# Four choices of 32 tokens per gather, and four column strips of the array for the weighted expert rows

### What does this kernel compute?

```
def peer(h, w_q, sub_k1, sub_k2, u_tab, v_tab):
    ...
        qh = (xb @ w_q).reshape(PEER_BLOCK, PEER_HEADS, 2, PEER_DK // 2)
        s1 = jnp.einsum('thd,hkd->thk', qh[:, :, 0], sub_k1).astype(jnp.float32)
        s2 = jnp.einsum('thd,hkd->thk', qh[:, :, 1], sub_k2).astype(jnp.float32)
        v1, i1 = lax.top_k(s1, PEER_TOPK)
        v2, i2 = lax.top_k(s2, PEER_TOPK)
        ...
        sc, pos = lax.top_k(cand, PEER_TOPK)
        eid = jnp.take_along_axis(cid, pos, axis=-1)
        g = jax.nn.softmax(sc, axis=-1)
        act = jax.nn.gelu(jnp.einsum('thed,td->the', u_tab[eid], xb).astype(jnp.float32), approximate=False)
        return jnp.einsum('the,thed->td', (g * act).astype(xb.dtype), v_tab[eid])
```

### Which lines change?

The 128 partitions of a gather now hold four choices of 32 tokens: partition 32k + i belongs to token i of strip j, choice k of four. So slot j of the ring serves strip j % 4. The dot product reads `hrep[:, j % 4]`, in which the 32 rows of h that belong to the strip stand four times; these copies are made by PE and ACT for every tile (`copies`). The weights' matrix is 128x32 (four blocks of 32x32 diagonals) and its matmul writes 32 partitions of `expert_sum`. PE waits for two diagonals and works two strips alternately. Numbers and gates of the choices are turned into the new order by small matmuls and two DVE copies (`pickc`). `h` holds two tiles instead of four, some stages wait for copies of h, and `post_norm` works on `expert_sum` in place.

```diff
+STRIPS = 4
+SW = P // STRIPS
...
-    walk = mod_pairs(0, (0, 1)) + [("norm", 0, 0)] + mod_pairs(0, (2, 3)) + [("msum", 0, 3)] + mixer0(0) + picks(0)[:2] + [("begin", 0, 0)]
+    walk = mod_pairs(0, (0, 1)) + [("norm", 0, 0)] + mod_pairs(0, (2, 3)) + [("msum", 0, 3)] + mixer0(0) + [copies(0)] + picks(0)[:3] + [("begin", 0, 0)]
...
             if stop % GPT == 0:
+                if stop // GPT not in (4, 6):
+                    out.append(copies(stop // GPT))
                 out.append(("close", stop // GPT - 1, 0))
...
-                    for j in range(RING):
-                        pe.wait_ge(diag_ready, q * RING + j + 1)
+                    for j in range(0, RING, 2):
+                        pe.wait_ge(diag_ready, q * RING + j + 2)
                         for c in range(2):
-                            mm = pe.matmul(expert_sum[:, c * 512:(c + 1) * 512], diag[:, j % NDIAG, :],
-                                           ring[:, j, D + c * 512:D + (c + 1) * 512],
-                                           start=(first and j == 0), stop=(last and j == RING - 1))
-                        mm.then_inc(slots_free, 1)
+                            for i in (j, j + 1):
+                                lo = SW * (i % STRIPS)
+                                mm = pe.matmul(expert_sum[lo:lo + SW, c * 512:(c + 1) * 512], diag[:, i, :],
+                                               ring[:, i, D + c * 512:D + (c + 1) * 512],
+                                               start=(first and i < STRIPS), stop=(last and i >= RING - STRIPS), skip_group_check=True)
+                                if c == 1:
+                                    mm.then_inc(slots_free, 1)
...
+            def copies(st):
+
+                p = st[2]
+                for j in range(STRIPS):
+                    for c in range(2):
+                        n = J[st] + 2 * j + c
+                        open_bank(n)
+                        for k in range(STRIPS):
+                            mm = pe.matmul(bank(n)[SW * k:SW * (k + 1), :], ident[:, SW * j:SW * (j + 1)], h[:, p % 2, c * 512:(c + 1) * 512],
+                                           start=True, stop=True, skip_group_check=True)
+                        mm.then_inc(bank_full[n % NB], 1)
...
-                            act.wait_ge(slots_free, q * RING + j + k + 1 + RING - NDIAG)
-                            act.activation(diag[:, (j + k) % NDIAG, :], ident, ACT.Copy, scale=wexp[:, b + k:b + k + 1]).then_inc(diag_ready, 1)
+                            act.wait_ge(slots_free, q * RING + j + k + 1)
+                            act.activation(diag[:, j + k, :], block_id, ACT.Copy, scale=wexp[:, b + k:b + k + 1]).then_inc(diag_ready, 1)
...
+            def copies(st):
+                for j in range(STRIPS):
+                    for c in range(2):
+                        copy_out(J[st] + 2 * j + c, hrep[:, j, c * 512:(c + 1) * 512], bank(J[st] + 2 * j + c)[:, :])
...
+                job_done(dve, n)
+                for k, dst in enumerate((eid, gates)):
+                    ins = dve.tensor_copy(dst[:, lo:lo + E // 2].rearrange("p (m j) -> p m j", j=STRIPS),
+                                          bank(n)[:, 0:E].rearrange("p (j e m) -> p e m j", j=STRIPS, e=2)[:, k])
+                    chains(ins) if k == 0 else do(ins)
...
-                        dve.tensor_tensor_reduce(out=r, in0=r, in1=h[:, t, :], scale=1.0, scalar=0.0, op0=ALU.mult,
+                        if first and j < STRIPS:
+                            job_drained(dve, first[0] + 2 * j + 1)
+                        dve.tensor_tensor_reduce(out=r, in0=r, in1=hrep[:, j % STRIPS, :], scale=1.0, scalar=0.0, op0=ALU.mult,
                                                  op1=ALU.add, accum_out=dots[:, b:b + 1]).then_inc(dots_ready, 1)
```

More of the change, by code:

```diff
@@ L105, in picks, with copies @@
     def picks(t):
-        return [(f"pick{x}{half}", t // 4, t) for half in range(2) for x in "ab"]
-    walk = mod_pairs(0, (0, 1)) + [("norm", 0, 0)] + mod_pairs(0, (2, 3)) + [("msum", 0, 3)] + mixer0(0) + picks(0)[:2] + [("begin", 0, 0)]
+        return [(f"pick{x}{half}", t // 4, t) for half in range(2) for x in "abc"]
+    def copies(p):
+        return ("copies", p // 4, p)
+    walk = mod_pairs(0, (0, 1)) + [("norm", 0, 0)] + mod_pairs(0, (2, 3)) + [("msum", 0, 3)] + mixer0(0) + [copies(0)] + picks(0)[:3] + [("begin", 0, 0)]
     q = 0
@@ L127, in first_experts @@
     def first_experts(l, s, t):
-        for st in parts("r", 8, l, s)[4:] + picks(t)[2:] + picks(t + 1):
-            if st[0][:5] != "pickb":
+        for st in parts("r", 8, l, s)[4:] + picks(t)[3:] + picks(t + 1):
+            if st[0][:5] not in ("pickb", "pickc"):
                 experts(1)
@@ L135, in order @@
     experts(1)
-    spread(mixer0(1) + picks(2)[:2], 2 * GPT - 10)
-    experts(2)
+    spread(mixer0(1) + picks(2)[:3], 2 * GPT - 11)
+    experts(3)
     first_experts(0, 1, 2)
@@ L146, in order @@
     walk += [("heads", 1, 1)] + parts("merge", 4, 1, 1) + [("post", 1, 1), ("ln2", 1, 1)] + parts("r", 8, 1, 1)[:4]
-    walk += picks(4)[:2] + [("begin", 1, 0)]
+    walk += [copies(4)] + picks(4)[:3] + [("begin", 1, 0)]
     first_experts(1, 1, 4)
@@ L191, in sooner @@
     for i in range(1, len(out) - 1):
-        if out[i][0] == "close" and out[i - 1][0] == "experts" and kind(out[i + 1][0]) in UNIT_STAGES + ("sc", "conv", "mod", "msum", "picka", "pickb"):
+        if out[i][0] == "close" and out[i - 1][0] in ("experts", "copies") and kind(out[i + 1][0]) in UNIT_STAGES + ("sc", "conv", "mod", "msum", "picka", "pickb"):
             out[i], out[i + 1] = out[i + 1], out[i]
@@ L206, in plan @@
         k = kind(name)
-        count = {"mod": 1, "msum": 1, "ln1": 4, "ln2": 4, "kv": 2, "rope": 3, "chan": 4, "mg": 1, "r": 4, "sc": 4, "gatesum": 1, "turnsum": 1, "score": 2,
+        count = {"mod": 1, "msum": 1, "copies": 8, "pickc": 1, "ln1": 4, "ln2": 4, "kv": 2, "rope": 3, "chan": 4, "mg": 1, "r": 4, "sc": 4, "gatesum": 1, "turnsum": 1, "score": 2,
                  "head": 4, "heads": 4}.get(k, 2 if k in UNIT_STAGES else 0)
@@ L258, in build @@
         x = sb("x", [P, TILES, D])
-        h = sb("h", [P, TILES, D])
+        h = sb("h", [P, NS, D])
+        hrep = sb("hrep", [P, STRIPS, D])
         ht = sb("ht", [P, KD, ST])
         rows = sb("rows", [P, 2, D])
-        gmod = sb("gmod", [P, 2, D])
+        gmod = sb("gmod", [P, D])
         lngb = sb("lngb", [P, 2, D])
@@ L273, in build @@
         rstd = sb("rstd", [P, 20])
-        gates = sb("gates", [P, TILES * E])
-        eid = sb("eid", [P, TILES * E], U32)
+        gates = sb("gates", [P, 2 * E])
+        eid = sb("eid", [P, 2 * E], U32)
         rows_idx = sb("rows_idx", [P, 2, RING], U32)
@@ L341, in build @@
         left = cut(256)
+        eg = cut(E).rearrange("p (k n) -> p k n", k=2)
         assert at <= AREA - 1408
@@ L359, in build, with normed, column_of @@
         mparts = (ring_all[:, 10 * D:11 * D].rearrange("p (k n) -> p k n", k=2), arena[:, AREA - 1408:AREA - 384].rearrange("p (k n) -> p k n", k=2))
-        og = h[:, 0:2, :]
-        hh = h[:, 2:4, :]
+        og = hrep[:, 0:2, :]
+        hh = hrep[:, 2:4, :]
+        spare = {(0, 1): arena[:, 0:D], (1, 0): arena[:, AREA - 1408:AREA - 384]}
+        def normed(st, i):
+            return spare[st[1:]] if i and st[0] == "ln1" and st[1:] in spare else h[:, i, :]
+        def column_of(q):
+            return (q // GPT % 2) * E + q % GPT * RING
+        block_id = con[:, C_BLK:C_BLK + SW]
         bank_full = [sem(f"bank_full{i}") for i in range(NB)]
@@ L385, in build @@
         scexp_ready = sem("scexp_ready")
+        eg_ready = sem("eg_ready")
         eid_ready = sem("eid_ready")
@@ L483, in mod @@
                         unit(a["w_mod"][1], i * UW)
+                    sp.wait_ge(lngb_used, 4)
+                    mod_row(0, 1, 5, gmod[:, :], "gmod")
                     sp.wait_ge(eid_ready, 8)
@@ L693, in turn_h @@
                         n = J[st] + 2 * i + j
-                        turn(n, [(bank(n)[:, c * P:(c + 1) * P], h[:, NS * s + i, (4 * j + c) * P:(4 * j + c + 1) * P]) for c in range(4)])
+                        turn(n, [(bank(n)[:, c * P:(c + 1) * P], normed(st, i)[:, (4 * j + c) * P:(4 * j + c + 1) * P]) for c in range(4)])
                 jobs_drained(pe, J[st] + 3)
@@ L789, in experts, with pickc @@
                         rows8(q, q % 2, q % GPT == 0, q % GPT == GPT - 1)
+            def copies(st):
[8 more added lines that the diff above has]
+                        mm.then_inc(bank_full[n % NB], 1)
+            def pickc(st):
+                n = J[st]
+                open_bank(n)
+                pe.wait_ge(eg_ready, 2 * st[2] + part(st) + 1)
+                for j in range(STRIPS):
+                    for k in range(STRIPS):
+                        mm = pe.matmul(bank(n)[SW * k:SW * (k + 1), 32 * j:32 * j + 32].rearrange("p (e m) -> p e m", e=2), ident[:, SW * j:SW * (j + 1)],
```

(82 more changed lines are left out.)

40 lines of the change are left out of this document (17 added, 23 removed).

### What does the profiler show before the change?

One profiled execution on the slowest core, in us unless ns is written; L12 is line 12 of the kernel. 1 busy time (PEld: TensorE's weight loads), 2 busy tenths in 40 slices (PEclk: granted clock), 3 DMA queues, 4 the chain that ended last, 5 costly groups with the idle time before them and its releaser, 6 DMA issues. The chain is left out here.

```text
span 2944.8 us, 26029 instructions
## 1 busy us (share of the span) xinstructions
PE 2221.8 (75%) x6928; PEld 1166.7 (40%) x6928; DVE 1661.8 (56%) x4003; ACT 902.1 (31%) x2699; POOL 964.4 (33%) x772
## 2 busy tenths in 40 slices
PE   5756595898678696977777768968855967877886
PEld 3525352464325362532222224546653622222222
DVE  1654569556685666677445344444446695455555
ACT  1120133435333233333233233322201343333333
POOL 0000233332243334334333325410002435646664
PEclk8778797998789898988989879978977989999999
DMA  7463597997689898989999989952335979999997
GB/s 235 138 200 131 235 418 303 375 400 298 257 359 371 344 388 359 387 342 387 415 394 417 399 341 423 419 221 86 115 107 196 402 304 395 427 398 427 428 427 331
DMA packets 241105, 957.32 MB, mean 325 GB/s; under 512 B 17096, under 2 KB 136392, under 8 KB 142032
## 3 DMA queue, kind: packets, MB, share of 16 engines
q0 software_dynamic: 110592, 805.36, 66.2%
q1 hardware_dynamic: 130400, 150.61, 15.3%
HBM read 954.76 MB, written 1.15 MB: 325 GB/s over the span
## 5 line engine op out<-in xcount | busy, mean ns | idle before, releaser
L776 PE MATMUL expert_sum<-ring,diag 128*128 128x512 f32 x3072 | 1471.1, 625 | 430.7 <-ACT diag L967 429.0
L623 POOL DMA_INDIRECT ring<-in_uv,rows_idx x768 | 964.2, 1255 | 1951.6 <-PE expert_sum L776 822.3
L1365 DVE CUSTOM_DVE_ANT_0 ring<-ring,h 128x1024 f32<-128x1024 f32 x768 | 924.5, 1223 | 744.0 <-DMA ring<-in_uv,rows_idx 739.7
L776 PEld LDWEIGHTS expert_sum<-ring,diag 128*128 128x128 f32 x3072 | 579.2, 198 | 1297.5 <-issue 656.7
L959 ACT ACTIVATE gel<-dots 128x1 f32<-128x1 f32 x768 | 153.6, 200 | 1047.9 <-DVE dots L1365 1047.6
L967 ACT ACTIVATE diag<-con,wexp 128x128 f32<-128x128 f32 x768 | 308.3, 401 | 25.2
L647 PE MATMUL bank<-ht,w 128*128 128x256 f32 x1216 | 271.9, 383 | 5.2 <-ACT ht L868 3.2
L647 PEld LDWEIGHTS bank<-ht,w 128*128 128x128 f32 x1216 | 232.8, 192 | 46.4 <-issue 15.6
L962 ACT ACTIVATE wexp<-gel,gates 128x1 f32<-128x1 f32 x768 | 226.1, 294 | 39.7
L647 PE MATMUL bank<-w,ht 128*128 128x256 f32 x960 | 212.4, 382 | 2.5 <-ACT ht L936 1.5
L647 PEld LDWEIGHTS bank<-w,ht 128*128 128x128 f32 x960 | 184.0, 192 | 32.7 <-issue 7.8
(11 more groups left out here) (152 smaller groups left out, 1228.0 us busy)
## 6 DMA issues: line engine op xcount, KB each, us to landing
w<-in_w_mod SPq DMA_DIRECT2D x48, 1024.0 KB, 8.8
w<-in_w_q SPq DMA_DIRECT2D x24, 1024.0 KB, 6.2
w<-in_ml_w_in SPq DMA_DIRECT2D x18, 1024.0 KB, 5.3
w<-in_ab_w_in SPq DMA_DIRECT2D x14, 1024.0 KB, 6.7
ring<-in_uv,rows_idx POOLq DMA_INDIRECT x768, 13.1
w<-in_ab_w_out SPq DMA_DIRECT2D x8, 1024.0 KB, 9.7
rows<-mod_d SPq DMA_DIRECT2D x14, 512.0 KB, 7.4
w<-in_ml_w_out SPq DMA_DIRECT2D x4, 1024.0 KB, 5.3
```

The costliest lines, as they stand in the source:

```text
L623: pool.indirect_dma_start(out=ring[:, j % RING, :], out_offset=None, in_=a[f"uv{l}"][:, :], in_offset=bass.IndirectOffsetOnAxis(ap=rows_id ...
L776: mm = pe.matmul(expert_sum[:, c * 512:(c + 1) * 512], diag[:, j % NDIAG, :], ring[:, j, D + c * 512:D + (c + 1) * 512], start=(first and ...
L1365: dve.tensor_tensor_reduce(out=r, in0=r, in1=h[:, t, :], scale=1.0, scalar=0.0, op0=ALU.mult, op1=ALU.add, accum_out=dots[:, b:b + 1]).the ...
```

### What were the times without the change?

| | before |
|---|---|
| time, median of 3 runs | 2941.81 us (2940.38 to 2944.78) |
| profiled execution: time, span | 2946.7 us, 2944.8 us |
| PE busy | 2221.8 us (75%) |
| of it the expert matmuls | 1471.1 us, 3072 records |
| DVE busy | 1661.8 us (56%) |
| ACT busy | 902.1 us (31%) |
| gathers | 768 of 1 MB, 66.2% of 16 DMA engines' span |
| all hardware DMA | 150.61 MB, 15.3% |

### What did the forecast say?

The prediction took the gathers' transfers to bound the expert stages, with PE work removed mostly buying nothing. Added costs of 35 us less 15 back made 20 us slower: 2960 us, range 2910 to 3000.

### Faster or slower?

The kernel now needs 1.6% more time.

The changed kernel takes 2991.89 us (median of 4 runs, 2984.94 to 2997.14) against 2943.3 us for the kernel before (median of 4, the three of the table and one more): a ratio of 1.0161 with an interval of 1.0138 to 1.0183, so it is 48.6 us slower. The profiled execution has a span of 2995.2 us.

What follows compares the result with a forecast made beforehand.

Steps and rivals of the forecast that it cites:

- the term for the transfers themselves: Expert stages late in the run: gathers' transfers bind, one gather takes 2.44 us; no change to that was put in the sum.
- the price of the pairs: After a top-k stall a pair is freed about 1.2 us later than one slot, some ten times; 10 to 15 us with DVE copies.
- The sum: Whole kernel: plus 35, less 15, so 20 us slower.
- Hardly any of it ends the wait in a saturated stretch: Saturated expert stretches: some 600 us of PE work go, but this hardly shortens the wait for transfers.
- about two deep: Expert matmuls on PE: two strips should overlap so, a slot costing an estimated 0.9 to 1.0 us.
- some 600 us: PE's expert matmuls over the whole run: the amount of work the change was to remove.
- The copies of h, 14 us of PE a set: Six added sets of copies of h, 64 records of 512 columns, each an estimated 14 us of PE.
- The longer gap should cost 5 to 8 us more each: Four tile ends inside the stream: nothing frees a slot during the copies of h; 20 to 32 us in all.
- The turned choices: Turning the choices into the new order costs about 3 us at each of two starts.
- 10 to 20 us back in the thin stretches: Thin stretches, DMA share 0.69 in one: PE's order holds slots there, so less PE work gives this time back.
- the strongest way to the other side: Thin stretches: if in-order PE, not DVE, holds most slots, 60 us come back, about 2905 us; faster overall given 0.3.
- The lower granted clock: Risk on the slow side: a lower clock (0.77 in the thin stretch) would stretch the copies, pushing the kernel towards 3000 us.

### Why was the prediction wrong?

The forecast was 20 us slower, 2960 us in a range of 2910 to 3000. The kernel became 48.6 us slower, 2992 us. The side and the range held; the sum was too small by more than half.

The main cause of the measured outcome is that the change, besides taking 473 us of busy time off PE, made three separate costs that stand on the path of the gathers. None of them is an amount of work on PE:

- The ring, the eight slots where the gathers land, began 128 bytes past a multiple of 512 bytes in each partition, because other tiles had changed in size. With only an unused tile of 384 bytes set ahead of it the kernel took 2962.52 us, 29 less, and a gather of the saturated stream 2.453 us in place of 2.485.
- PE waited for two slots and freed two. With one slot at a time it took 2963.46 us, 28 less, though PE was busy 241 us longer.
- ACT made the eight copy-outs of h before the square root that DVE waited for. With the root first it took 2975.37 us, 16.5 less.

With all three edits the kernel took 2924.93 us, 17 us faster than before the change: they are the whole loss and more.

The step that failed is the term for the transfers themselves. The prediction took for granted that a gather would go on taking 2.44 us and put nothing for it in the sum; it came to some 25 to 29 us. Besides, the price of the pairs was too low, and the terms were added up wrongly. Point by point:

- The sum: 20 to 32 us at the tile ends, some 6 at the two starts and 10 to 15 for the pairs make 36 to 53 us. The sum went on with 35, just under their low end. With the middle, about 44, and 15 us back it would have been about 30 us slower.
- "Hardly any of it ends the wait in a saturated stretch": right as to PE. The expert matmuls became 544 us shorter, and where the DMA share was 1.01 that bought nothing. But there a gather took 2.485 us, before 2.452: 1.3% of every gather. By the Trainium skill, page "DMA: Bandwidth & Descriptors", section "How a descriptor splits into AXI transactions", a transaction moves up to 256 B and has to start at a 256 B boundary, and a descriptor that doesn't start on one reads from the boundary below at the cost of unused beats. By that rule a row of 8 KB that starts 128 bytes past a boundary makes 260 beats in place of 256, an estimate of 1.6%; the packets measured 313.7 ns against 309.0, which is 1.5%, so the trace agrees in size. The page tells of reads and these addresses are where the rows land, so that it is the same mechanism isn't shown here; only the address was changed in the run.
- Two strips overlap "about two deep", a slot costs 0.9 to 1.0 us: right at the upper clock level, where a pair took 1.91 us. Over the whole run a slot took 1.21 us, as a pair at the lower level took 3.41, and PE lost 473 us and not some 600. The two deep were taken from matmuls on four strips with 256 columns, which ran about twice as fast as whole-array ones; that this held for two strips with 512 was in part luck, for it did not hold for the copies.
- The copies of h, 14 us of PE a set: too high. They go to four strips with 512 columns. A set at the upper level, with no other work between, took 7.19 us for its 64 records, 0.11 us each against 0.44 us of a whole-array record, nearly four times as fast; the six sets took 58.6 us in all, 9.8 each. The Trainium skill, page "TensorEngine Tiling (Array Packing)", section "Theoretical Speedup", gives up to four times for operands of at most 32; the trace agrees for these copies.
- "The longer gap should cost 5 to 8 us more each" at the tile ends: the amount was right (5.7, 5.9, 8.3 and 6.9 us, the first with the tile behind it), the mechanism was mostly wrong, so the amount was luck. It wasn't that PE freed no slot while it made the copies. It was a root that waited 5.56 us behind copy-outs in ACT's order; with the root moved, three of the four tile ends were as short as with no copies at all (14.4 to 14.8 us against 14.2 to 15.1), and the first was 2.7 us longer.
- The pairs were priced at 1.2 us for each of ten restarts after a top-k stall, 10 to 15 us with the turn's DVE copies: mis-sized. One slot at a time gave 28 us. The one restart that was compared was 1.1 us later with pairs, as forecast. Left out was that in the stream a slot's refill starts 8.1 us after its dot in place of 5.3, so the queue holds less when an interruption comes.
- The turned choices: forecast 3 us at each of two starts. The first dot came 4.1 us later, with a set of copies in that start as well; the stage ahead of the second start became 1.4 us shorter.
- "10 to 20 us back in the thin stretches": the changed kernel shows no such gain from first dot to last outside the shift at the first tile end. In the kernel with all three edits, the span from the first dot to the last is 25 us shorter than before the change, 15 of them up to the first dot of tile 2 (831 us against 846), so a gain of that size is there once the three costs are gone. That PE's shorter work earns it is likely but argued only: the order of the stages differs there as well. The 60 us of the strongest way to the other side came in neither kernel.
- The lower granted clock was named as a risk. It did fall, from 0.89 to 0.77 on average, as PE went from 80.77 us busy in 100 to 55.03 in the stream. It didn't slow the gathers: with the ring moved, the clock stayed at 0.77 and 29 us came back. It rose to 0.87 when slots were freed one at a time, so a share in those 28 us is possible and wasn't measured apart; PE's matmuls other than the expert ones were some 30 us less busy there.

### What carries over to other kernels?

When tiles change in size, look at where the target of the bandwidth-bound transfers begins before and after; a stream that is saturated in both traces at two rates (427 and 422 GB/s here) is a reason to look at addresses, and not at engines alone. Where several engines share a ring, look at the time from a slot's dot to its refill and not only at each engine's busy time: here pairs took 259 us off the expert matmuls and lengthened the refill from 5.2 to 8.1 us, and the kernel was 28 us slower with them. Work given to an idle in-order engine still delays what is behind it: put the small result that somebody waits for ahead of the bulk.

### What did the runs show of the hardware that wasn't expected?

- 8 KB rows landing in SBUF at byte 123008 of a partition (128 past a multiple of 512) took 313.7 ns per packet, at 123904 or 123392 (multiples of 512) 309.0 to 309.3 ns, with either order of the rows and with slots freed in pairs or singly. Other offsets were not run.
- The granted clock followed how PE's work lay in time. In the stream it was 1.00 at 2.0 us of matmuls every 2.45 us (before the change), 1.00 at 1.9 us every 2.49 us (one slot at a time), and 0.77 with bursts of 1.9 to 3.4 us every 5 us (pairs, the same number of records), the trace alternating between the 1.2 and 2.4 GHz levels.
- Four records of 512 columns on one strip took 1.90 us, eight on two strips in turn 1.91 us, and 64 on four strips 7.19 us, all at the upper level.
